# Gathering expert rows in halves on both partition halves, with three and four buffers

**Profile.** The page is one execution under the profiler, slowest core; times in us unless marked ns, Lnnn a source line. Parts: engine busy times, 40 slices in busy tenths (PEclk is TensorE's granted clock), DMA queues, the critical chain, the costliest instruction groups (busy, mean ns, idle before and its releaser), DMA issues.

```text
span 3218.8 us, 47773 instructions
## 1 busy us (share of the span) xinstructions
PE 3098.7 (96%) x19650; PEld 2839.5 (88%) x19650; DVE 2220.9 (69%) x3286; ACT 1659.5 (52%) x2489; POOL 452.6 (14%) x271
## 2 busy tenths in 40 slices
PE   7999999999999998989999898899999999999999
PEld 6999988999999887879898798899999988787777
DVE  4466566555555445556545579989988888888887
ACT  5453455444444345454444535489965555555454
POOL 1000000000000000000000005322222223444331
PEclk9999999999999999999999899899999999999999
DMA  5543344555555564645344556688899999999997
GB/s 183 187 158 123 125 160 157 183 182 184 184 183 189 192 195 154 195 151 170 106 138 138 183 171 207 214 269 282 286 322 345 333 322 346 388 370 370 363 381 253
DMA packets 189577, 727.76 MB, mean 226 GB/s; under 512 B 21136, under 2 KB 21264, under 8 KB 180144
## 3 DMA queue, kind: packets, MB, share of 16 engines
q1 hardware_dynamic: 160832, 585.44, 54.2%
q0 software_dynamic: 28160, 137.51, 11.8%
q10 hardware_dynamic: 368, 1.75, 0.2%
HBM read 719.24 MB, written 4.19 MB: 225 GB/s over the span
## 4 chain that ended last, share of the span: by engine, by line
PE 65%; DMA 17%; DVE 12%; ACT 3%; issue 2%; POOL 0%; ACTq 0%; DVEq 0%; POOLq 0%
PE b L1955 65%; DMA hsb<-in_dnr,ex 8%; DMA aaf<-in_up,ex 8%; DVE wlo L1196 3%; DVE aaf L1193 3%; DMA raw<-in_dn 1%; DVE hsr L1196 1%; DVE hsb L1857 1%; DVE ar L1185 1%; PE b L1963 1%; ACT oh L606 0%; DMA raw<-in_up 0%; ACT whi L610 0%; DVE aa L1193 0%; DVE asb L1196 0%
## 5 line engine op out<-in xcount | busy, mean ns | idle before, releaser
L1196 DVE TENSOR_TENSOR wlo<-raw,whi 128x1024 fp32r<-128x1024 f32 x1008 | 1245.4, 1245 | 605.1 <-ACT whi L610 603.9
L1955 PE MATMUL b<-aa,whi 128*128 128x256 f32 (+1 forms) x7744 | 1636.4, 306 | 13.3 <-DVE wlo L1196 11.8
L610 ACT ACTIVATE whi<-raw 128x1024 fp32r<-128x1024 f32 x1030 | 1076.0, 1055 | 706.8 <-DMA raw<-in_up 213.0
L1955 PE MATMUL b<-aa,wlo 128*128 128x256 f32 (+1 forms) x4896 | 1305.8, 271 | 0.0
L1955 PEld LDWEIGHTS b<-aa,whi 128*128 128x128 f32 x7744 | 1272.9, 192 | 21.5 <-issue 10.0
L1955 PEld LDWEIGHTS b<-aa,wlo 128*128 128x128 f32 x4896 | 941.0, 193 | 0.0
L1955 PE MATMUL b<-whi,asb 128*128 128x512 f32 x1092 | 370.2, 393 | 20.2 <-DVE wlo L1196 16.5
L1955 PE MATMUL b<-whi,aa 128*128 128x512 f32 x1152 | 367.1, 397 | 10.8 <-DVE aa L1196 7.3
L610 ACT ACTIVATE ar<-b 128x512 f32<-128x512 f32 (+2 forms) x149 | 82.8, 559 | 442.6 <-PE b L1955 429.1
L1955 PE MATMUL b<-wlo,asb 128*128 128x512 f32 x728 | 284.6, 391 | 0.0
L1955 PEld LDWEIGHTS b<-whi,asb 128*128 128x128 f32 x1092 | 206.2, 189 | 73.0 <-issue 26.4
(11 more groups left out here) (168 smaller groups left out, 2597.3 us busy)
## 6 DMA issues: line engine op xcount, KB each, us to landing
raw<-in_dn SPq DMA_DIRECT2D x256, 512.0 KB, 5.2
raw<-in_up SPq DMA_DIRECT2D x182, 512.0 KB, 7.6
raw<-in_wgu SPq DMA_DIRECT2D x176, 512.0 KB, 3.6
raw<-in_wdn SPq DMA_DIRECT2D x88, 512.0 KB, 3.6
raw<-in_w1fm SPq DMA_DIRECT2D x74, 512.0 KB, 3.6
raw<-in_w2fm SPq DMA_DIRECT2D x74, 512.0 KB, 3.6
raw<-in_wo SPq DMA_DIRECT2D x64, 512.0 KB, 3.6
hsb<-in_up SPq DMA_DIRECT2D x44, 512.0 KB, 5.8
```

The lines of the kernel that those rows point to most:

```text
L610: return e.activation(o, i, ACT.Copy)
L1196: return e.tensor_tensor(o, a, high.bitcast(F32), ALU.subtract)
L1955: return e.matmul(o, l, r, start=start, stop=stop)
```

**Timings so far.**

| what | value |
| --- | --- |
| median of 3 | 3209.22 us (3205.69 to 3210.1) |
| profiled execution | 3220.56 us, span 3218.8 us, granted clock 0.984 |
| TensorE (PE) busy | 3098.7 us, 96% |
| VectorE (DVE) busy | 2220.9 us, 69% |
| ScalarE (ACT) busy | 1659.5 us, 52% |
| GpSimd (POOL) busy | 452.6 us, 14% |
| bytes moved | 727.76 MB, mean 226 GB/s |
| products of gathered rows (L1857), first and last start | 2058.9 and 2712.6 us |
| stage UP, 256 blocks | about 2610 to 3213 us |
| 2800 to 2900 us: TensorE, VectorE busy; DMA share, GB/s | 97.01, 87.28 us; 0.98, 369 |

**Computes.**

```python
def peer_ffn(hn, w_query, sub_keys, expert_down, expert_up):
    q = (xt @ w_query).reshape(t, PEER_HEADS, 2, PEER_HALF)
    scores = jnp.einsum('thcd,hckd->thck', q, sub_keys)
    top_s, top_i = lax.top_k(scores, PEER_TOPK)
    cand_s = top_s[:, :, 0, :, None] + top_s[:, :, 1, None, :]          # 16 x 16 per head
    cand_i = top_i[:, :, 0, :, None] * PEER_N_KEYS + top_i[:, :, 1, None, :]
    best_s, best_pos = lax.top_k(cand_s, PEER_TOPK)
    expert_idx = jnp.take_along_axis(cand_i, best_pos, axis=-1)
    gates = jax.nn.softmax(best_s, axis=-1)
    u = expert_down[idx]                                                 # gathered rows of 2048
    act = jax.nn.gelu(jnp.einsum('thk,td->thk', u, xb))
    vv = expert_up[idx]
    return jnp.einsum('thk,thkd->td', gb * act, vv)

h = h + peer_ffn(hn, ...)
```

**Modification.** In the order of the code:

- A gathered row of an expert is now half a row on each half of the partitions: partitions 0 to 63 take the first 1024 columns for the 64 tokens, 64 to 127 the last 1024, for the same expert of each token. One table of indices serves both matrices. The tokens' own rows (HS) are cut the same way.
- The down rows go through three buffers instead of two. The two half products of an expert now lie on two partition halves, so a small DMA swaps them (DOTX) before they are added.
- The up rows come as 128 gathers of 128 x 1024 through four buffers, where there were 64 of 128 x 2048 through two.
- The sum starts from the residual, loaded into ACC, and is written out from there. The move of half the sum and two additions at the end go.
- GpSimd makes no low parts; VectorE makes all.
- The picks are spread over more blocks (34 instead of 24 for each half of the tokens), and the products start 54 instead of 44 blocks into D, one every 15/8 blocks; the up sums come two in three blocks.
- In the second up unit TensorE's wait for the last sum of D is split in two.

```diff
-SPARSE0 = 44
+SPARSE0 = 54
-HELP = range(U["D"] + 1, U["D"] + 44)
...
-            GBD = [hsb[:, i * 1024:(i + 1) * 1024] for i in range(2)]
-            HS = hsb[:, 2048:4096]
-            GBU = [aaf[:, i * 2048:(i + 1) * 2048] for i in range(2)]
-            ACC = aaf[:, 4096:6144]
+            GBD = [hsb[:, i * 1024:(i + 1) * 1024] for i in range(3)]
+            HS, HS2 = hsb[:, 3072:4096], hsb[0:TS, 2048:3072]
+            GBU = [aaf[:, i * 1024:(i + 1) * 1024] for i in range(4)]
+            ACC = aaf[:, 4096:5120]
...
-        upr = up.rearrange("i j d -> (i j) d")
+        upr = up.rearrange("i j (b d) -> (i j b) d", b=2)
...
# sync
+                if n == U["UP"] + 28:
+                    for b in range(2):
+                        e.dma_start(ACC[b * TS:(b + 1) * TS, :], kept[0:TS, b * 1024:(b + 1) * 1024])
...
-            e.wait_ge(s_top, 2)
-            e.dma_start(out[0:TS, :], H5[1][0:TS, :]).then_inc(s_out, 16)
+            e.wait_ge(s_acc, 128)
+            for b in range(2):
+                e.dma_start(out[0:TS, b * 1024:(b + 1) * 1024], ACC[b * TS:(b + 1) * TS, :])
...
# gpsimd
-            for n in HELP:
-                if n % 2:
-                    e.wait_ge(s_hi, n + 1)
-                    e.tensor_tensor(WLO[SLOT[n]], RAW[SLOT[n]], WHI[SLOT[n]].bitcast(F32), ALU.subtract)
...
             for g in range(128):
-                if g >= 2:
-                    e.wait_ge(s_dot, g - 1)
-                e.indirect_dma_start(GBD[g % 2], None, dnr, ...IDX[1 + g % 2][:, g // 2:g // 2 + 1])
+                if g >= 3:
+                    e.wait_ge(s_dot, g - 2)
+                e.indirect_dma_start(GBD[g % 3], None, dnr, ...IDX[:, g:g + 1])
...
-            for g in range(64):
-                if g >= 2:
-                    e.wait_ge(s_acc, g - 1)
-                e.indirect_dma_start(GBU[g % 2], None, upr, ...IDX[0][:, g:g + 1])
-            e.dma_start(MV, ACC[TS:128, :]).then_inc(s_mv, 16)
+            e.wait_ge(s_dot, 128)
+            for b in range(2):
+                e.dma_start(DOTX[b * TS:(b + 1) * TS, :], DOT[TS - b * TS:128 - b * TS, :])
+            for g in range(128):
+                if g >= 4:
+                    e.wait_ge(s_acc, g - 3)
+                e.indirect_dma_start(GBU[g % 4], None, upr, ...IDX[:, g:g + 1])
...
# vector
             def lo(n):
-                if n < NU and not (n in HELP and n % 2):
+                if n < NU:
...
             def topk():
-                    yield
-                    yield
+                    for _ in range(3):
+                        yield
                     for h4 in range(0, 8, 4):
-                        yield from top16([...], 1)
-                        yield
-                        yield
+                        yield from top16([...], 2)
+                        for _ in range(3):
+                            yield
...
             def sparse():
                 for g in range(128):
-                    e.wait_ge(s_gd[g % 2], 16 * (g // 2 + 1))
-                    e.tensor_tensor_reduce(GBD[g % 2], GBD[g % 2], HS[:, (g % 2) * 1024:(g % 2) * 1024 + 1024], ...
-                                           DOT[:, g % 2, g // 2:g // 2 + 1])
-                    yield
+                    e.wait_ge(s_gd[g % 3], 16 * (g // 3 + 1))
+                    e.tensor_tensor_reduce(GBD[g % 3], GBD[g % 3], HS, ..., DOT[:, g:g + 1])
+                    yield
+                    if g % 8 < 7:
+                        yield
+                for _ in range(3):
                     yield
-                tt(CF, DOT[:, 0, :], DOT[:, 1, :], ALU.add)
+                e.wait_ge(s_dx, 32)
+                tt(CF, DOT, DOTX, ALU.add)
...
-                for g in range(64):
-                    stt(ACC, GBU[g % 2], c, ACC, ALU.mult, ALU.add).then_inc(s_acc, 1)
-                    yield
-                    yield
-                    yield
-                tt(r, r, ACC[0:TS, :], ALU.add)
-                tt(r, r, MV, ALU.add)
+                for g in range(128):
+                    stt(ACC, GBU[g % 4], CF[:, g:g + 1], ACC, ALU.mult, ALU.add).then_inc(s_acc, 1)
+                    yield
+                    if g % 2:
+                        yield
...
# tensor, second up unit
-                    e.wait_ge(s_sum, 64)
+                    e.wait_ge(s_sum, 63)
```

More of the change, by code:

```diff
@@ L17 @@
 LA, NB = 3, 3
-SPARSE0 = 44
+SPARSE0 = 54
 TS, ND = 64, 192
 SCRATCH = 8320
-PICKED, PICK0, PICK1 = 160, 64, 60
+PICKED, PICK0, PICK1 = 160, 63, 60
 END = object()
@@ L370, in build @@
             GE = [a.rearrange("p (a t) -> p a t", a=2) for a in (onet[:, 0:2 * ND], ex5[:, 768:768 + 2 * ND])]
[L371 to L376, removed]
+            SEL, CF, DOTX = ex5[:, 0:64], ex5[:, 64:192], ex5[:, 192:320]
+            TAB = ex5[:, 512:768].rearrange("p (c k) -> p c k", c=2)
+            IDX, SPG = TAB[:, 0, :].bitcast(U32), TAB[:, 1, :]
+            DOT = small[:, 64:192]
             PJ, PNI, PNG, PG = [ah3[:, 3 * c:3 * c + 3, 0:TS] for c in range(4)]
@@ L381, in build @@
             TAB0 = al3[0:TS, 4:12, 0:TS].rearrange("p (c b) k -> p c b k", b=2)
-            GBD = [hsb[:, i * 1024:(i + 1) * 1024] for i in range(2)]
-            HS = hsb[:, 2048:4096]
-            GBU = [aaf[:, i * 2048:(i + 1) * 2048] for i in range(2)]
-            ACC = aaf[:, 4096:6144]
-            MV = AGf[0:TS, 4096:6144]
+            GBD = [hsb[:, i * 1024:(i + 1) * 1024] for i in range(3)]
+            HS, HS2 = hsb[:, 3072:4096], hsb[0:TS, 2048:3072]
+            GBU = [aaf[:, i * 1024:(i + 1) * 1024] for i in range(4)]
+            ACC = aaf[:, 4096:5120]
             OT = [AGf[:, 6144 + i * 512:6144 + (i + 1) * 512] for i in range(4)]
@@ L411, in build @@
         s_z, s_zs, s_q, s_sp, s_sc = [sem(f"s_{k}") for k in ("z", "zs", "q", "sp", "sc")]
-        s_mxh, s_mxl, s_pad, s_pad2, s_pth, s_ptl = [sem(f"s_{k}") for k in ("mxh", "mxl", "pad", "pad2", "pth", "ptl")]
+        s_mxh, s_mxl, s_pad, s_pth, s_ptl = [sem(f"s_{k}") for k in ("mxh", "mxl", "pad", "pth", "ptl")]
         h_v, h_a, h_p, g_v, g_a = [sem(k) for k in ("h_v", "h_a", "h_p", "g_v", "g_a")]
@@ L425, in build @@
         s_half, s_sum, s_gl, s_gm, s_ash, s_asl = [sem(f"s_{k}") for k in ("half", "sum", "gl", "gm", "ash", "asl")]
[L427 to L431, removed]
+        s_hd, s_hs, s_hsd, s_spt, s_spd = [sem(f"s_{k}") for k in ("hd", "hs", "hsd", "spt", "spd")]
+        s_gd, s_gu, s_dx = [sem(f"s_gd{i}") for i in range(3)], [sem(f"s_gu{i}") for i in range(4)], sem("s_dx")
+        s_dot, s_act, s_gel, s_acc, s_sel = [sem(f"s_{k}") for k in ("dot", "act", "gel", "acc", "sel")]
+        s_h5, s_ot, s_f0, s_fin = [sem(f"s_{k}") for k in ("h5", "ot", "f0", "fin")]
         def two(src, n0, n1):
@@ L487, in _ @@
                     e.dma_start(PT, pT).then_inc(s_pt, 16)
+                if n == U["UP"] + 28:
+                    e.wait_ge(s_u, U["UP"])
+                    e.wait_ge(s_hd, 32)
+                    for b in range(2):
+                        e.dma_start(ACC[b * TS:(b + 1) * TS, :], kept[0:TS, b * 1024:(b + 1) * 1024]).then_inc(s_h5, 16)
                 if n == U["UP"] + 190:
                     e.wait_ge(s_asl, 43)
-                    e.wait_ge(s_hd, 32)
-                    e.dma_start(H5[1][0:TS, :], kept[0:TS, :]).then_inc(s_h5, 16)
                 if n == U["UP"] + 205:
@@ L504, in _ @@
                 e.dma_start(RAW[SLOT[n]], seq[n]).then_inc(s_w[SLOT[n]], 16)
-            e.wait_ge(s_top, 2)
-            e.dma_start(out[0:TS, :], H5[1][0:TS, :]).then_inc(s_out, 16)
+            e.wait_ge(s_acc, 128)
+            for b in range(2):
+                e.dma_start(out[0:TS, b * 1024:(b + 1) * 1024], ACC[b * TS:(b + 1) * TS, :]).then_inc(s_out, 16)
             for j in range(8):
@@ L513, in _ @@
                     e.dma_start(out[TS + 128:256, r], H5[1][TS:128, r]).then_inc(s_out, 16)
-            e.wait_ge(s_out, 16 * 9)
+            e.wait_ge(s_out, 16 * 10)
         @block.gpsimd
@@ L571, in _ @@
             e.wait_ge(s_hs, 1)
-            e.dma_start(HS[TS:128, :], HS[0:TS, :]).then_inc(s_hsd, 16)
-            for n in HELP:
-                if n % 2:
-                    e.wait_ge(s_hi, n + 1)
-                    e.tensor_tensor(WLO[SLOT[n]], RAW[SLOT[n]], WHI[SLOT[n]].bitcast(F32), ALU.subtract).then_inc(
-                        s_lo[SLOT[n]], 1)
+            e.dma_start(HS[TS:128, :], HS2).then_inc(s_hsd, 16)
             e.wait_ge(s_spt, 1)
             for b in range(2):
-                e.dma_start(TAB[b * TS:(b + 1) * TS], TAB0[:, :, b, :]).then_inc(s_spd, 16)
+                e.dma_start(TAB[b * TS:(b + 1) * TS].rearrange("p c (b k) -> p c b k", b=2),
+                            TAB0[:, 2 * b:2 * b + 2]).then_inc(s_spd, 16)
@@ L581, in _ @@
             e.wait_ge(s_spd, 32)
+            e.wait_ge(s_hsd, 16)
             for g in range(128):
-                if g >= 2:
-                    e.wait_ge(s_dot, g - 1)
```

(83 more changed lines are left out.)

**Forecast.** VectorE, full during the picks, and later the gathers were taken to pace the kernel. Picks 5 us lost, down gathers 18 us and up gathers 9 us won: -22 us, 3187 us, range 3155 to 3217.

**Outcome.** The kernel now needs 1.3% less time.

The changed kernel takes 3170.16 us (3166.32 to 3171.59, 4 runs) where the kernel before takes 3209.66 us on the same chip: 39.5 us faster, a ratio of 0.9873 with a 95% interval of 0.9855 to 0.9892. Run again on another chip, beside one of the experiments, it took 3166.90 us, a ratio of 0.9859 (0.9832 to 0.9886) to the kernel before on that chip. The forecast was 3187 us, 3155 to 3217.

What follows compares the result with a forecast made beforehand.

Steps and rivals of the forecast that it cites:

- the up rows: Up gathers: with four half-size buffers the 58.4 us wait before the sums mostly goes, TensorE sets the pace; 9 us won.
- the floor: Up stage: TensorE's pace of 2.32 us for a block's 10 products, against 2.36 us from about 603 us over 256 blocks.
- The picks: About 1940 to 2100 us: low parts moved to VectorE, only some held by twenty more blocks of room; 5 us lost.
- 22 low parts of 1.245 us come to VectorE, 27 us: In the picks: work VectorE takes on, 22 low parts of 1.245 us each, 27 us.
- The down rows: Down gathers: three buffers let a 7.58 us transfer span three products; 18 us won.
- VectorE's 52 us of waiting: Down gathers: VectorE's 52 us wait goes, but VectorE is nearly full there anyway, so 18 us counted, not 52.
- My floor for D: Stage D: TensorE alone ran 432 products in 59.28 us, 2.20 us for the 16 of a block.
- The clock may stop falling: In the picks: TensorE's granted clock, 0.83 in one slice, may stop falling; no separate size given.
- The way to slower: Picks: full VectorE passes 27 us to TensorE, later cannot use earlier gathers; only 9 us return, 3227 us; slower 0.15.
- Twice as many half-width sums: Up stage: twice as many sums of half the width cost the same work, if half of 2349 ns holds.

**Why the prediction was right, and its terms were not.**

The change made the kernel 39.5 us faster, 3209.66 to 3170.16 us. Direction and range held; the forecast gain of 22 us was little more than half of it, and the three terms behind it were all off. That they add up to a time inside the range is in part luck: two were too small or of the wrong sign, one too large. The measured terms below come from one profiled execution of each kernel and add up to 47.7 us, since that execution of the kernel before was 11 us slower than its median; each may be some us too large. A block is one weight block of 128 x 1024; a ratio is to the kernel before, run on the same chip.

- **Main cause: the up rows (forecast 9 us won, measured about 21).** With two buffers of whole rows a gather could be issued only when the sum two before it was done. Landing (11.6 us in the median) and sum (2.35 us) took longer than the two turns of 6.80 us that TensorE's pace allows, so gathers paced the stage. Four buffers of half rows hold the same bytes but refill one quarter at a time. Stage UP from block 64 on went from 456.1 to 435.3 us, and VectorE's 58.4 us of waiting for up rows went to nothing. When the half rows were fetched and summed in pairs, with the rest of the changed kernel left as it was, that stage took 453.0 us and the kernel 3187.27 us (ratio 0.9906 instead of 0.9873 and 0.9859, about 13 us). The mechanism was forecast; the step that failed was the floor. I took TensorE's pace from the last 52 us of the kernel, 224 products or 2.32 us for the 10 of a block, and read the stage's length as 603 us. It was 610.1 us (2600.6 to 3210.7 us), and undisturbed blocks take 36.27 / 16 = 2.27 us, which nearly every block after the 32nd now does. But the last 52 us end in products that belong to no block (group, count, busy us, mean ns):

```profile
L1955 PE MATMUL b<-ar,ex 128*64 128x512 f32 x5 | 2.4, 602 | 0.0
```

Up to the first of them 220 products, 22 blocks, took 50.1 us, 2.28 us each. I had also held that the DMA engines, busy all the time by their share, could give no more. They went from 369 to 387 GB/s in the same stretch at a share of 0.98 and 1.01. A busy share near 1 was no ceiling.

- **The picks (forecast 5 us lost, measured 18.6 us won).** The step that failed was "22 low parts of 1.245 us come to VectorE, 27 us". I did not look at what GpSimd's help cost: VectorE's own low part was held while GpSimd's ran and took up to 3.4 us instead of 1.22 beside one part, once 6.99 us beside three in a row, and in the picks 44 of them lost 23.7 us that way. So VectorE got 27 us of work and 24 us back. The hold agrees with the Trainium skill, SBUF — State Buffer, section "Who interferes with whom": a VectorE instruction with two inputs in SBUF and a GpSimd instruction that reads SBUF cannot run together, and the later one waits for the whole of the other. Here a 1.22 us subtraction of two operands grew by about 2.2 us beside a 2.4 us part, and a reduction of one operand did not grow. That the help was worth little explains why 5 us were not lost, not what was won. With the picks packed into 24 blocks for each half of the tokens, as before, putting GpSimd's parts back changed the blocks of picks and gates by 0.4 us (471.3 and 471.7 us); with the picks spread over 34, by 6.3 us (464.3 and 470.6 us). Packing the picks and giving GpSimd its parts back, together, cost 7.7 us (3174.55 against 3166.90 us on one chip); each alone cost 6 to 7 us in the trace, too little for the whole time to resolve. So the wider spacing and the relief won only together. About 11 us of the 18.6 are not isolated; the later start of the products is the candidate.

- **The down rows (forecast 18 us won, measured about 8).** I set about a third of VectorE's 52 us of waiting to TensorE's account. From block 176 of D to block 64 of UP, VectorE waited 46.9 us for down rows before and not at all after, but these blocks took only 8.3 us less, so most of that wait had been covered. My reading of it, not run by itself: a wait of VectorE reaches TensorE only when the low parts that are made ahead run out. My floor for D was also misread, 432 products in 59.28 us or 2.20 us for the 16 of a block: 80 of them are products of the gates (the last of these groups):

```profile
L1955 PE MATMUL b<-aa,whi 128*128 128x384 f32 x177 | 51.3, 361 | 0.0
L1955 PE MATMUL b<-aa,wlo 128*128 128x192 f32 x176 | 42.5, 252 | 0.0
L1955 PE MATMUL b<-oh 128*128 128x128 f32 x80 | 10.8, 278 | 0.4 <-ACT oh L606 0.4
```

The other 353 are 22 blocks, 2.69 us each beside the gates; undisturbed blocks of D take 36.4 / 16 = 2.28 us. The third buffer is still needed, because the change also lets the products come faster: with two buffers at the new pace the kernel took 3195.40 us, about 22 us more by the ratio, and VectorE waited 57.7 us for down rows.

- **The clock.** "The clock may stop falling" was half right. 1.00 is the upper of the clock's two levels, 2.4 GHz; a value below it means that part of the stretch ran at 1.2 GHz. From 2000 to 2020 us, where TensorE had been waiting for VectorE, it is 1.00 instead of 0.83; but after the stall that is left at the end of the picks it is 0.87 from 2100 to 2120 us.

- **The way to slower** (VectorE passes 27 us of low parts to TensorE and cannot use the earlier gathers) did not come about: VectorE got nearly as much back as it took over, and TensorE no longer starved in the picks until their end. Twice as many half-width sums cost little: 128 x 1279 ns is 163.7 us, against 148.0 us for the 63 whole ones and one more.

**What to carry to other kernels.**

For a ring of gather buffers compare the time from one issue to the freeing of that buffer (landing, wait, use) with the turns that the bound engine leaves it; here, with the same memory, more and smaller buffers refilled sooner. Take the bound engine's floor from a stretch without any wait, by counting its instructions of one kind, and not from its busy share, from a line that adds up several kinds, or from the last stretch of the kernel. Before counting work that a helper engine takes over, compare the mean time of the helped engine's own instructions with and without the helper.

**What the runs showed of the hardware.**

VectorE's subtraction of two 128 x 1024 operands went from 1.22 to 3.42 us beside a GpSimd subtraction of 2.4 us, so in the kernel before the help was worth about 3 us of 27. Fetching expert rows in pieces of 512 KB instead of 1 MB went with more throughput, 387 against 369 GB/s; in pairs the same pieces gave 365 GB/s, so it was not the size of the piece but how soon a buffer was refilled. The Trainium skill, DMA: Bandwidth & Descriptors, section "Measured (HBM→SBUF, 128 partitions, SWDGE, issued from GpSimd)", advises batching transfers to 1 MiB or more. It does not carry over to this ring of fixed size beside a full stream of weights: stage UP from block 64 on took 456.1 us with whole rows, 453.0 us with the halves in pairs and 435.3 us with them one by one, and the measurement decides.
